# Feed-forward tiles transposed by a DMA instead of by the matrix engine, in a bidirectional encoder block on eight cores

### What is the reference?

```python
x = x + merged @ w_out                 # this x is "x2" in the kernel
h2 = rmsnorm(x, norm2_g)               # x * rsqrt(mean(x*x) + 1e-6) * norm2_g
x = x + (silu(h2 @ w_ffn_gate) * (h2 @ w_ffn_up)) @ w_ffn_down   # 1024 -> 2816 -> 1024
return rmsnorm(x, norm_f_g)
```

### Which lines change?

In blocks 1 to 7 the transposition is taken from PE and DVE (steps 5 and 6 above) and given to a DMA: SP issues `dma_start_transpose` from `xn0` straight into `h2T` once DVE has scaled the tile (`turn_n`). As nothing then multiplies with the norm weight along the partitions, the weight comes ahead of the transposition: DVE's scaling becomes an operation on two tiles (`scalar_tensor_tensor`, the tile times its own factor times the weight `g2b`). `g2b` is a new input of 128 x 1024 float32, loaded by SP when the tiles of block 0 have been transposed, over constants that are then no longer needed (the identity for PE's transpositions among them). The square of tile j (which writes into `xn0`) and its scaling now wait for the DMA transposition of tile j-1 (`h2_in`). During block 0 the squares and scalings of the second to fourth tile stand further back, behind gate tiles 11 and 12, 15 and 16, 19 and 20; in the later blocks their places are as before. Block 0's own tiles are prepared as before. One Silu buffer moves to another place, and one semaphore of the first part (`ca_in`) is merged with another (`bc_in`).

```diff
+        SCALES = [(3, 12, 16, 20), (3, 7, 11, 15)]
...
         def pe_ffn():
...
-                PE.wait_ge(h2T_done, 4 * (n + 1))
+                if n == 0:
+                    PE.wait_ge(h2T_done, 4)
+                else:
+                    PE.wait_ge(h2_in, 64 * n)
...
-                    if n + 1 < NF and mo in (5, 9, 13, 17):
-                        pe_ffn_tr(4 * (n + 1) + mo // 4 - 1)
...
         def act_square_n(j):
...
+            elif j == 4:
+                A.wait_ge(ntr_done, 4)
             else:
-                A.wait_ge(ntr_done, j)
+                A.wait_ge(h2_in, 16 * (j - 4))
...
         def act_ffn():
...
-                    if n + 1 < NF and mo in (2, 6, 10, 14):
-                        act_square_n(4 * (n + 1) + mo // 4)
+                    if n + 1 < NF and mo + 1 in SCALES[n > 0]:
+                        act_square_n(4 * (n + 1) + SCALES[n > 0].index(mo + 1))
...
         def dve_scale_n(j):
...
+            if j < 4:
+                DV.tensor_scalar(out=xnb[j % 2], in0=nslot(j), scalar1=rstd[:, 32 + j:33 + j], scalar2=None,
+                                 op0=ALU.mult).then_inc(xnn_done, 1)
+            else:
+                if j == 4:
+                    DV.wait_ge(gf_in, 32)
+                else:
+                    DV.wait_ge(h2_in, 16 * (j - 4))
+                DV.scalar_tensor_tensor(out=xn0, in0=nslot(j), scalar=rstd[:, 32 + j:33 + j], in1=g2b,
+                                        op0=ALU.mult, op1=ALU.mult).then_inc(xnn_done, 1)
...
         def dve_ffn():
...
-                    if n + 1 < NF and mo in (3, 7, 11, 15):
-                        dve_scale_n(4 * (n + 1) + mo // 4)
-                    if n + 1 < NF and mo in (5, 9, 13, 17):
-                        dve_evac_n(4 * (n + 1) + mo // 4 - 1)
+                    if n + 1 < NF and mo in SCALES[n > 0]:
+                        dve_scale_n(4 * (n + 1) + SCALES[n > 0].index(mo))
...
             SP.dma_start(out=gft, in_=gf_d).then_inc(gf_in, 16)
+            SP.wait_ge(h2T_done, 4)
+            SP.dma_start(out=g2b, in_=g2_d).then_inc(gf_in, 16)
             SP.wait_ge(out_done, 64)
+
+            def turn_n(j):
+                n, sub = j // 4, j % 4
+                SP.wait_ge(xnn_done, j + 1)
+                if n >= 2:
+                    SP.wait_ge(fu_done, NMF * (n - 1))
+                SP.dma_start_transpose(out=h2T[n % 2][:, :, sub * 128:(sub + 1) * 128], in_=xn0).then_inc(h2_in, 16)
...
                     if s < 3:
                         load_r(4 * n + s)
+                    if n + 1 < NF:
+                        turn_n(4 * (n + 1) + s)
```

More of the change, by code:

```diff
@@ L53, in build @@
     gf_d = dram_in("gfb", [128, D])
+    g2_d = dram_in("g2b", [128, D])
     cst_d = dram_in("cst", [128, NCST])
@@ L246, in build @@
         gft = view(0, [1024], F32)
-        sgf = [view(6720 + 512, [FB], F32), sgf1]
+        g2b = view(4096, [1024], F32)
+        sgf = [view(W2 + 40960, [FB], F32), sgf1]
         nb = [view(R4 + 36864, [1024], F32), view(0, [1024], F32)]
@@ L267, in build @@
         rc_done, attn_done, aotr_done, attnT_done = sem("rc_done"), sem("attn_done"), sem("aotr_done"), sem("attnT_done")
-        bc_in, ca_in, pre_done = sem("bc_in"), sem("ca_in"), sem("pre_done")
+        bc_in, pre_done = sem("bc_in"), sem("pre_done")
         tab_act, tab_dve, tab_ready, tab_step = sem("tab_act"), sem("tab_dve"), sem("tab_ready"), sem("tab_step")
@@ L293, in build @@
         x2_out = [sem("x2_out%d" % k) for k in range(4)]
-        gf_in = sem("gf_in")
+        gf_in, h2_in = sem("gf_in"), sem("h2_in")
         wgu_in, wfd_in = [[sem("%s%d" % (w, k)) for k in range(len(CH))] for w in ("wgu_in", "wfd_in")]
@@ L744, in pe_ffn_tr @@
                 PE.wait_ge(h2T_done, j - 1)
-            pb, xn = bankb((2 if j < 4 else 6) + j % 2), xnb[j % 2] if j < 4 else xn0
+            pb, xn = bankb(2 + j % 2), xnb[j % 2]
             for k in range(8):
@@ L1158, in coefs @@
             def coefs():
-                DV.wait_ge(ca_in, 16)
+                DV.wait_ge(bc_in, 64)
                 ts(CA, CA, C("sgn2"), ALU.mult)
@@ L1445, in dve_scale_n @@
                 DV.wait_ge(ntr_done, j - 1)
-            DV.tensor_scalar(out=xnb[j % 2] if j < 4 else xn0, in0=nslot(j), scalar1=rstd[:, 32 + j:33 + j], scalar2=None,
-                             op0=ALU.mult).then_inc(xnn_done, 1)
+            if j < 4:
[8 more added lines that the diff above has]
+                                        op0=ALU.mult, op1=ALU.mult).then_inc(xnn_done, 1)
         def dve_evac_n(j):
-            n, sub = j // 4, j % 4
             DV.wait_ge(ntr_done, j + 1)
[L1452 to L1455, removed]
+            DV.tensor_tensor(out=h2T[0][:, :, j * 128:(j + 1) * 128],
+                             in0=bankb(2 + j % 2).rearrange("p (k c) -> p k c", k=8),
                              in1=gT[1].unsqueeze(2).to_broadcast([128, 8, 128]), op=ALU.mult).then_inc(h2T_done, 1)
@@ L1480, in dve_ffn @@
                     if i == 0:
-                        DV.wait_ge(gf_in, 16)
+                        DV.wait_ge(gf_in, 32)
                     DV.scalar_tensor_tensor(out=xr, in0=xr, scalar=rstd[:, 64 + i:65 + i], in1=gft,
@@ L1660, in sp_program @@
                     SP.wait_ge(pre_done, 1)
-                    SP.dma_start(out=sgf1, in_=CT1_d).then_inc(ca_in, 16)
+                    SP.dma_start(out=sgf1, in_=CT1_d).then_inc(bc_in, 16)
                 if t == 9:
@@ L1850 @@
         "w_out": f(w_out)[0], "w_fg": f(w_ffn_gate)[0], "w_fu": f(w_ffn_up)[0], "w_fd": f(w_ffn_down)[0],
+        "g2b": np.ascontiguousarray(np.broadcast_to(f(norm2_g).reshape(1, D), (128, D))),
         "gfb": np.ascontiguousarray(np.broadcast_to(f(norm_f_g).reshape(1, D), (128, D))),
```

### What does the profiler show before the change?

How to read it: one execution, slowest core, us unless ns; L and a number is a source line. 1 busy time by engine, 2 the same in 40 slices (tenths; PEclk the granted TensorE clock), 3 DMA queues, 4 the chain that set the end, 5 groups by cost and what they waited for, 6 DMA issues and landing times.

```text
span 1895.1 us, 31221 instructions; the slowest of 8 cores (1888.1 to 1895.1 us)
## 1 busy us (share of the span) xinstructions
PE 1806.3 (95%) x10344; PEld 915.4 (48%) x10344; DVE 861.1 (45%) x1443; ACT 674.3 (36%) x1252; POOL 450.0 (24%) x465
## 2 busy tenths in 40 slices
PE   5999798799999989999999999999999999999998
PEld 3666455455555544444444444444444444444443
DVE  4887588646666616565723232322322223232222
ACT  3644498777787760001012121211212112121111
POOL 2000588636446514242520000000000000000000
PEclk9999899899999999999999999999999999999999
DMA  9533433675445468999696210202102021120201
GB/s 238 185 99 98 93 107 116 159 182 166 154 144 171 134 151 270 263 247 271 208 194 118 78 56 34 89 12 79 56 34 90 12 100 34 45 89 12 78 1 56
DMA packets 99085, 223.78 MB, mean 118 GB/s; under 512 B 22392, under 2 KB 57780, under 8 KB 92212
## 3 DMA queue, kind: packets, MB, share of 16 engines
q1 hardware_dynamic: 61012, 153.07, 24.9%
q0 software_dynamic: 24768, 28.88, 10.6%
q10 hardware_dynamic: 13152, 39.85, 5.5%
HBM read 174.07 MB, written 76.01 MB: 132 GB/s over the span
## 4 chain that ended last, share of the span: by engine, by line
PE 83%; DVE 4%; issue 4%; DMA 3%; ACT 3%; POOL 2%; SPq 1%; DVEq 0%; ACTq 0%; POOLq 0%
PE psum L783 16%; PE psum L764 16%; PE psum L769 16%; PE psum L593 10%; PE psum L704 6%; PE psum L718 6%; PE psum L433 2%; PE psum L473 2%; PE psum L690 2%; PE psum L610 1%; PE psum L476 1%; PE psum L405 1%; DMA tabs<-arena 1%; PE psum L494 1%; PE psum L747 1%
## 5 line engine op out<-in xcount | busy, mean ns | idle before, releaser
L764 PE MATMUL psum<-arena 128*128 128x512 bf16 x1408 | 332.6, 379 | 1.4 <-DVE arena L1430 1.3
L769 PE MATMUL psum<-arena 128*128 128x512 bf16 x1408 | 332.6, 379 | 0.0
L1466 DVE TENSOR_TENSOR arena<-psum,arena 128x512 bf16<-128x512 f32 x176 | 121.6, 691 | 425.3 <-PE psum L769 415.7
L783 PE MATMUL psum<-arena 128*128 128x512 bf16 x1408 | 305.2, 379 | 0.0
L1023 ACT ACTIVATE arena<-psum 128x512 f32<-128x512 f32 x176 | 104.8, 596 | 450.3 <-PE psum L764 448.6
L593 PE MATMUL psum<-arena 128*128 128x512 bf16 x1024 | 231.9, 379 | 9.9 <-ACT arena L933 9.7
L783 PEld LDWEIGHTS psum<-arena 128*128 128x128 bf16 x1408 | 137.8, 98 | 166.1
L769 PEld LDWEIGHTS psum<-arena 128*128 128x128 bf16 x1408 | 137.8, 98 | 166.1
L1583 POOL TENSOR_SCALAR arena<-arena 128x1 f32<-128x1 f32 x64 | 12.2, 190 | 863.6 <-ACT arena L1031 537.3
L764 PEld LDWEIGHTS psum<-arena 128*128 128x128 bf16 x1408 | 136.4, 98 | 161.4 <-issue 2.4
L593 PEld LDWEIGHTS psum<-arena 128*128 128x128 bf16 x1024 | 99.1, 98 | 118.9 <-issue 12.5
(11 more groups left out here) (149 smaller groups left out, 2262.0 us busy)
## 6 DMA issues: line engine op xcount, KB each, us to landing
arena<-x SPq DMA_DIRECT2D x64, 512.0 KB, 6.9
arena<-x2s SPq DMA_DIRECT2D x64, 512.0 KB, 4.4
tabs<-arena SPq DMA_DIRECT2D x16, 1024.0 KB, 3.9
arena<-tabs SPq DMA_DIRECT2D x32, 512.0 KB
sgs<-arena ACTq DMA_DIRECT2D x16, 1024.0 KB, 6.9
arena<-sgs SPq DMA_DIRECT2D x16, 1024.0 KB, 10.7
x2s<-arena ACTq DMA_DIRECT2D x32, 512.0 KB, 8.4
y<-arena SPq DMA_DIRECT2D x32, 512.0 KB, 2.6
```

The costliest lines, as they stand in the source:

```text
L764: ins = PE.matmul(bank(mo % 2), lhsT=wfg[mo // 4][:, k, ms], rhs=hh[:, k, :], start=k == 0, stop=k == 7)
L769: ins = PE.matmul(bank(2 + mo % 2), lhsT=wfu[mo // 4][:, k, ms], rhs=hh[:, k, :], start=k == 0, stop=k == 7)
L783: ins = PE.matmul(bank(4 + half), lhsT=aT[:, mo, sub * 128:(sub + 1) * 128], rhs=wfd[mo // 4][:, mo % 4, half * 512:(half + 1) * 512], sta ...
L1466: DV.tensor_tensor(out=aT[:, mo, :], in0=bank(2 + mo % 2), in1=sgf[mo % 2], op=ALU.mult).then_inc(aT_done, 1)
```

### What were the times without the change?

| | |
|---|---|
| median of 3 runs | 1899.78 us (1898.56 to 1901.45) |
| the profiled execution's own time | 1896.12 us |
| its span (first to last instruction, slowest core) | 1895.1 us |
| spans of the eight cores | 1888.1 to 1895.1 us |
| mean granted TensorE clock of the cores | 0.991 to 0.993 |
| busy: PE / DVE / ACT / POOL | 1806.3 / 861.1 / 674.3 / 450.0 us |
| feed-forward part | from 963 us to the end |

### Faster or slower?

New time over old: 0.9927, so faster.

The changed kernel takes 1885.86 us, median of four runs (1885.03 to 1887.67), against 1900.62 us for the kernel before in the same comparison: a ratio of 0.9927, 95% interval 0.9914 to 0.9940. That is 14 us less (11 to 16 by the interval); 12.0 were forecast, to 1887.8.

The account below looks back on a forecast made before the run. PE's own stream was taken to bound the feed-forward part. Profiled execution: 1896.12 - 12.46 (transpositions) + 0.5 (block 0) = 1884.2 us; median forecast 1899.78 - 11.96 = 1887.8 us, range 1885.0 to 1895.5.

Parts of the forecast that it names:

- PE's time: Feed-forward part: 28 tiles of 8 transpositions leave PE at 0.445 us a tile, 12.46 us gained.
- DVE and the longer scaling: Evacuation (1.21 us) leaving DVE gives nothing; two-input scaling takes 1284 ns against 0.74 us, ending 0.54 us later, covered.
- W: Time from scaling's end until transposition and next tile's load have landed: taken as 9 us, 7.2 us of it free.
- pace 10.2: Limit from three gaps in a block, places 13.8 us apart: W over 10.2 us drags each following tile further.
- loss 3W - 33.7 a block: Stall cost in us in each of six blocks once W is over 11.2; the whole gain gone at W = 11.9.
- ACT is late and PE is not: Forecast case: W between 7.2 and 11.2 us, the square waiting up to 2 us without idle PE.
- A: Rival: slow transposition, ACT's wait replaces PE's work from W = 11.9 us on; 1940 us at W 14.1; chance 0.14.
- B: Rival: W between 11.2 and 11.9 us, stalls of 0 to 12 us eat most of the gain; 1897 us; chance 0.05.
- W of 8 to 9: In-between estimate: issue in 1024 rows of 256 bytes costs SP 0.32 + 3.5 us, next load lands 4.1 us later.
- Block 0: First feed-forward block, beside POOL's weight loads: cost of stalls and the g2b load taken as 0.5 us, bounds 0 to 5.
- a landing over 8 us: Sign of being wrong: the DMA transposition takes over 8 us to land.
- C: Rival: PE keeps gaps where the transpositions stood, held by the Silu; 1899 us, no change; chance 0.03.

Follow-up runs that it names:

- early_places: The changed kernel with block 0's squares and scalings back at gate tiles 3, 7, 11 and 15, as in later blocks: 1905.93 us, ratio to before 1.0037.

### Why was the prediction right, and where it missed?

*PE's time.* Right: 0.445 us a tile, 28 tiles. Blocks shorter by 1.78 us show it, and the work put back takes it away again to 0.01 us a block. Of the 12.46 us the feed-forward part shows 12.2, as block 0's stalls grew a little.

*DVE and the longer scaling.* Right: 1.27 us, under cover. The evacuation gave nothing.

*The wait W and its room.* The room (7.2 us free, pace 10.2, loss 3W - 33.7 a block) holds: 18.6 and 77.6 us where it gave 16 and 73. W itself was the mis-sized term: I took 9 us, it is 5.5, as SP needs 1.2 us for the issue and not 3.8; the landing, 3.1 us after the issue, comes ahead of the load's. So the forecast's "ACT is late and PE is not" didn't come to pass; the squares are on time. That is why A and B fell. (The 3.4 ns a piece behind the 3.8 us was worked out wrongly: 408 ns over the 128 pieces named are 3.2. It moves the W of 8 to 9 by 0.2 us.) Of the two pages of the Trainium skill, 8 pieces at 1309 ns each ("VectorE: DVE Perf Modes", The three transpose paths) would have been an estimated 10.5 us where the trace has 3.1. As fast as a plain DMA (the Trainium skill, "Advanced Engine Details and Errata", X-Bar Transpose (TRN2)) agrees roughly with free engines: the 256 KB land in 3.1 us, an output store of 512 KB in 2.6, a load of 512 KB in 4.0. It does not hold beside POOL's loads, with 10.8 us and more for 256 KB against 8.7 for a plain load of 512 KB.

*Block 0.* The cost came out as written, about nothing (stalls of 1.3 us as a mean of the cores, 1.1 before), but one term behind it was wrong. I let the contention stretch a landing as it stretches a plain load, to 8.7 us; the transpositions took 18.3 and 10.8 us and held the loads behind them. So one of its signs of being wrong, a landing over 8 us, did show, though in block 0 alone. The bound for this step, up to 5 us, was met because the new places have room for W of 30 us and 13.3. At the second gap that was partly luck: W there was 12.2 us on the profiled core and 14.0 and 14.1 on two others. The prediction priced these places as a detail; `early_places` shows that 20 us hang on them, more than the whole gain. A rival that named them was missing.

*C* fell: no gaps are left where the transpositions stood.

### What carries over to other kernels?

Where one engine's stream is the time, work that leaves it is worth its price in that stream (here to 0.01 us a block), and the question is only which wait comes in its place. Write that wait's room down before the change: the distance to the due time, the slack until the bound engine notices, and the pace at which lateness adds up from one tile to the next; here the third was reached first. And look at what else is in flight where the new transfer runs: with the places of the later blocks the same transfer had room in six blocks and not in the first.

### What was not expected of the hardware?

*Transpositions beside other DMA traffic.* 3.1 us (median) with free engines; 10.8 to 22.7 us beside POOL's last weight loads, where a plain load of twice the size had 8.7. The page of the changed kernel counts its packets:

```profile
DMA packets 128796, 231.62 MB, mean 123 GB/s; under 512 B 51976, under 2 KB 87364, under 8 KB 121924
```

Whole trace against whole trace there are 29,600 more packets under 512 bytes (22392 before), some 1056 for each of the 28 transpositions or 66 for each DMA engine. That so many small packets take turns with POOL's large ones would explain the slowness; no run here tested it.

*The clock after a stall.* In `early_places` on core 7 the granted clock (the third number from the end) fell while PE was idle, and PE's first matmuls afterwards ran at the lower of its two levels, 1.2 GHz:

```profile
1000.00:1007.00 7.00, 0.00 (x0) 0.00 (x0) 0.00 (x0) 1.32 (x3) 0.01 (x1) 0.50 1.07 246
1007.00:1011.00 4.00, 3.54 (x9) 1.31 (x10) 2.52 (x3) 0.80 (x2) 0.73 (x2) 0.50 1.10 177
1011.00:1015.00 4.00, 4.00 (x18) 1.65 (x16) 0.69 (x1) 0.60 (x1) 0.00 (x0) 0.86 1.05 174
1015.00:1025.00 10.00, 8.72 (x41) 3.75 (x39) 0.69 (x1) 0.60 (x1) 0.00 (x0) 1.00 1.09 170
```

A stall of 3.9 us did the same at 1027.63. Of the 23 us that block 0 lost there, 18.1 are idle time and 4.7 are these slow matmuls, so the two long stalls cost more than their length. The one of 1.56 us at 980.87 did not: its matmuls took 1.89 us, as ahead of it.
